# A hybrid attention and state-space layer: the scaling of the gated scan output as a product with a scalar and a row of ones

### What is the reference?

```python
y_f = ssd_scan(xs, dt_f, -jnp.exp(a_log_fwd), bm, cm)
y_b = flip(ssd_scan(flip(xs), flip(dt_b), -jnp.exp(a_log_bwd), flip(bm), flip(cm)))
y = y_f + y_b + d_skip[:, None] * xs
y = y.reshape(b, s, SSM_INNER) * jax.nn.silu(z)
# grouped RMS norm: 2 groups of 256 channels, each with its own factor per row
y = rms_norm(y.reshape(b, s, SSM_GROUPS, SSM_INNER // SSM_GROUPS),
             ssm_norm_g.reshape(SSM_GROUPS, SSM_INNER // SSM_GROUPS))
...
x = x + jnp.concatenate([attn, ssm], axis=-1) @ w_out
hm = rms_norm(x, ln_mlp_g)
x = x + jnp.square(jax.nn.relu(hm @ w_mlp_up)) @ w_mlp_down
```

### What was edited?

Both scalings keep their place, their inputs, their output and their semaphores. Each is now a product of three: the data, the per-row scalar, and a tile of ones that is already in SBUF (`ones_f`, 128x128, f32), read twice over by a stride of zero. The 256 channels are viewed as 2 x 128 for this.

```diff
                     if c is not None:
                         V.wait_ge(a_rs5, c + 1)
-                        V.tensor_scalar(ynb[c % 2][:, 0:256], ya[c % 2][:, 0:256], ss5[:, c, 2:3], None, ALU.mult)
-                        V.tensor_scalar(ynb[c % 2][:, 256:512], ya[c % 2][:, 256:512], ss5[:, c, 3:4], None, ALU.mult).then_inc(v_yn, 1)
+                        for g in range(2):
+                            ins = V.scalar_tensor_tensor(ynb[c % 2][:, g * 256:(g + 1) * 256].rearrange("p (a k) -> p a k", k=128),
+                                                         ya[c % 2][:, g * 256:(g + 1) * 256].rearrange("p (a k) -> p a k", k=128), ss5[:, c, 2 + g:3 + g],
+                                                         bc(ones_f[:], 2, 1, [128, 2, 128]), ALU.mult, ALU.mult)
+                        ins.then_inc(v_yn, 1)
```

### Where does the old version spend its time?

How to read it: one execution, slowest core, us unless ns; L and a number is a source line. 1 busy time by engine, 2 the same in 40 slices (tenths; PEclk the granted TensorE clock), 3 DMA queues, 4 the chain that set the end, 5 groups by cost and what they waited for, 6 DMA issues and landing times.

```text
span 1138.0 us, 21327 instructions; the slowest of 8 cores (1131.9 to 1138.0 us)
## 1 busy us (share of the span) xinstructions
PE 944.0 (83%) x6522; PEld 476.6 (42%) x6522; DVE 665.7 (58%) x1216; ACT 504.8 (44%) x779; POOL 469.8 (41%) x583
## 2 busy tenths in 40 slices
PE   0458988986876786777865988999999999999998
PEld 0124443433544454444531543444444444444443
DVE  5666777751579899999963551525161607070706
ACT  1335555524987897987971663120202030303030
POOL 8234234322686776875850004242415151505050
PEclk9979999997999898998996998999999999999999
DMA  9726555455613443334349435222222222222007
GB/s 152 137 56 119 123 108 111 84 79 86 167 43 84 79 89 74 108 76 101 100 60 178 130 112 74 37 38 38 38 38 37 38 38 38 37 38 38 1 5 292
DMA packets 105230, 93.35 MB, mean 82 GB/s; under 512 B 69280, under 2 KB 88096, under 8 KB 105120
## 3 DMA queue, kind: packets, MB, share of 16 engines
q1 hardware_dynamic: 86608, 68.42, 25.7%
q0 software_dynamic: 18512, 23.56, 14.0%
HBM read 84.98 MB, written 14.81 MB: 88 GB/s over the span
## 4 chain that ended last, share of the span: by engine, by line
PE 49%; DVE 22%; issue 12%; ACT 7%; SPq 3%; DMA 3%; POOL 2%; DVEq 1%; ACTq 0%; POOLq 0%
PE p_psU L1252 20%; PE p_psD L1264 19%; ACT s_PT L923 4%; PE p_ps_l L749 3%; DVE s_zu L991 2%; DVE s_x L1203 2%; DVE s_zu L984 1%; PE p_psQ L362 1%; ACT s_scr L1169 1%; PE p_ps_o L761 1%; DVE s_state L976 1%; SPq L738 1%; ACT s_scrq L431 1%; POOL s_xsw L836 1%; DMA s_xin<-x 1%
## 5 line engine op out<-in xcount | busy, mean ns | idle before, releaser
L1282 DVE TENSOR_TENSOR s_x<-s_x,p_psD 128x512 f32<-128x512 f32 x256 | 176.0, 688 | 269.6 <-PE p_psD L1264 266.8
L923 ACT ACTIVATE s_PT<-p_ps_l 128x1024 bf16<-128x1024 f32 x256 | 248.9, 1020 | 21.3 <-PE p_ps_l L749 18.1
L1273 ACT ACTIVATE s_rl<-p_psU 128x512 bf16<-128x512 f32 x128 | 76.4, 597 | 343.6 <-PE p_psU L1252 339.6
L1252 PE MATMUL p_psU<-s_hT,s_wup 128*128 128x512 bf16 x1024 | 224.2, 381 | 1.6 <-DVE s_hT L1192 1.6
L1264 PE MATMUL p_psD<-s_wdn,s_actT 128*128 128x512 bf16 x1024 | 222.3, 379 | 0.0
L749 PE MATMUL p_ps_l<-s_QT,s_KT 96*128 96x512 bf16 x512 | 164.9, 406 | 60.3 <-ACT s_PT L923 50.6
L1239 POOL TENSOR_TENSOR s_actT<-s_rl 128x512 bf16<-128x512 bf16 x128 | 132.9, 1038 | 121.9 <-ACT s_rl L1273 117.1
L1252 PEld LDWEIGHTS p_psU<-s_hT,s_wup 128*128 128x128 bf16 x1024 | 100.4, 98 | 124.0 <-issue 4.3
L1264 PEld LDWEIGHTS p_psD<-s_wdn,s_actT 128*128 128x128 bf16 x1024 | 100.3, 98 | 120.7
L761 PEld LDWEIGHTS p_ps_o<-s_Vt,s_PT 128*128 128x128 bf16 x2048 | 102.9, 101 | 70.2 <-issue 16.8
L761 PE MATMUL p_ps_o<-s_Vt,s_PT 128*128 128x65 bf16 x2048 | 110.4, 199 | 0.7 <-ACT s_PT L923 0.7
(11 more groups left out here) (189 smaller groups left out, 1327.6 us busy)
## 6 DMA issues: line engine op xcount, KB each, us to landing
s_accb<-accd SPq DMA_DIRECT2D x32, 512.0 KB, 5.1
s_xin<-x SPq DMA_DIRECT2D x16, 512.0 KB, 3.7
s_wup<-w_up POOLq DMA_DIRECT2D x8, 1024.0 KB, 10.6
s_wdn<-w_dn POOLq DMA_DIRECT2D x8, 1024.0 KB, 9.6
s_xt<-x SPq DMA_DIRECT2D x16, 512.0 KB, 3.6
out<-s_x SPq DMA_DIRECT2D x16, 512.0 KB, 2.7
xsc<-s_xst SPq DMA_DIRECT2D x24, 128.0 KB, 4.4
s_wX<-w_in POOLq DMA_DIRECT2D x8, 256.0 KB, 23.3
```

The source lines that it names most:

```text
L923: A.activation(PT[i % NPT][:], ps_l[i % NPL][:], AF.Exp, scale=96 ** -0.5).then_inc(a_E, 1)
L1252: ins = T.matmul(psU[iu % 4][:], lhsT=wup[sl][:, dc, tk(fc)], rhs=hT[:, dc, tb * 512:(tb + 1) * 512], start=dc == 0, stop=dc == 7)
L1273: A.activation(rl[iu % 2][:], psU[iu % 4][:], AF.Relu).then_inc(a_rl, 1)
L1282: V.tensor_tensor(x1[:, t, cs], x1[:, t, cs], psD[n % 4][:], ALU.add).then_inc(v_acc, 1)
```

### How fast was the old version?

| what | value |
|---|---|
| time, median of 3 runs (lowest to highest) | 1137.91 us (1137.73 to 1139.32) |
| the profiled execution's own time | 1139.09 us |
| its span on the slowest core, core 0 | 1138.0 us |
| spans of the 8 cores | 1131.9 to 1138.0 us |
| busy over the span: TensorE, VectorE, ScalarE, GpSimd | 83%, 58%, 44%, 41% |
| granted TensorE clock, 460 to 520 us | 0.94 of full speed |
| busy in the 60 us from 460 to 520 us: TensorE | 46.93 us |
| ... VectorE | 56.45 us |
| ... ScalarE | 51.29 us |
| ... GpSimd | 44.23 us |

### Faster or slower?

Run time went up by 0.54%.

The kernel with the change is slower: the ratio to before is 1.0054, with a 95% interval of 1.004 to 1.0068. On 1137.91 us that is 6.1 us (4.6 to 7.7 us), so about 1144.1 us. The plain medians of 16 runs each, 1144.53 us and 1146.77 us for before, contain runs in which some cores had a lower granted clock; the ratio leaves these out.

The account below looks back on a forecast made before the run. VectorE was taken to set the scan's pace, busy 56.45 of 60 us; 4.5 us more on it, partly absorbed to about 3.5 us, gave 1137.9 + 3.5 = 1141.4 us, range 1136.5 to 1146 us.

Parts of the forecast that it names:

- The wait stays: At the two scalings of each scan chunk, the new form still sits out a GpSimd instruction, as L1040 does.
- 0.14 us per instruction, 4.5 us on VectorE: Each scaling works 0.14 us longer after its wait; 2 instructions x 16 chunks make 4.5 us more on VectorE.
- A part of this is absorbed, so I count about 3.5 us: In the scan, VectorE's some 3.5 us of slack in 60 us absorbs part of the 4.5 us, leaving about 3.5 us.
- The rival: Scalings do not wait for GpSimd: 1.67 us less per chunk, up to 26 us, near 1112 us; chance one in eight.

### Why was the prediction right in its direction and too small in its size?

**The main cause.** The scaling of the scan output stands on VectorE's list in a stretch where VectorE is busy 56.45 of 60 us. In 13 of the 16 chunks each of its two instructions first waits out a GpSimd instruction and then does its work. The change leaves the wait and lengthens the work behind it from 0.15 us to 0.28 us, since a product with a second tensor goes through its 256 columns at half the rate of a product with a scalar alone: 128 columns more cost 136 ns (337 and 473 ns), while 256 columns more cost the plain product 132 ns (344 and 476 ns). The 32 scalings took 3.9 us more in all, and the kernel 6.1 us. That it is this length, and neither the form nor the second operand, was shown from both sides: the old form made twice as long (512 columns) gave a ratio of 1.0055, the same as the change's 1.0054; the new form made half as long (128 columns) gave 1.0004 (0.9995 to 1.0014).

**The wait stays: right.** The prediction took from the sum of squares, which ended 0.29 us after a GpSimd instruction, that the new form would wait too. It did: the median of the 32 instructions is 1260 ns, while the shortest takes 473 ns, and in a chunk on core 0 the pair ended 0.28 us after GpSimd's instruction. By the Trainium skill, page "SBUF — State Buffer", section "SBUF: two separate sides", VectorE and GpSimd share one pair of ports under an exclusive lock, which a VectorE instruction takes either in a mode that uses both ports or with two inputs from SBUF; by that rule old and new form both wait, and the traces agree (2.41 us and 2.67 us for a pair).

**0.14 us per instruction, 4.5 us on VectorE: right.** Measured were 0.26 us per pair where both wait, and 3.9 us over all 32 instructions (39.1 us in place of 35.2 us). The pair's delay also appears on GpSimd, whose instruction between the two scalings went from 1.09 to 1.22 us, as the prediction had said. A small miss: alone, the new instruction takes 473 ns and not the 410 ns of the sum of squares. It costs nothing here, since nearly all of them wait, and what counts is the end after the wait.

**"A part of this is absorbed, so I count about 3.5 us": wrong, and this is the step that failed.** The prediction set the 3.5 us by which VectorE was not busy in 60 us against its 4.5 us, with no working. On the whole nothing was absorbed. In a chunk in which TensorE's clock stayed full in both kernels, the distance from its first mask to that of the next chunk grew from 14.64 to 14.91 us, by all of the pair's 0.27 us. The stretch of the scan, from the first to the last exponential of the decays, grew by 6.4 us (256.0 to 262.4 us, mean of 8 cores) and the kernel by 6.1 us, 1.6 times the direct 3.9 us. With only one of the two scalings changed, a direct delay of at most 2.1 us likewise became 3.6 us (ratio 1.0032, 1.0021 to 1.0043).

The traces show two additions to the direct delay, neither of which the prediction had. The first is TensorE's clock. Where the clock in the same chunk fell to a granted 0.89, it took 15.03 us before (one core of eight) and 15.2 to 15.3 us after (five cores of eight): up to 0.4 us more than at the full clock, in either kernel. Over the scan stretch the granted clock fell from 0.918 to 0.897; at the price of that chunk (0.4 us for 0.11 x 15.3 = 1.7 us of clock lost) the further 6.0 us of clock lost (0.103 x 262.4 less 0.082 x 256.0) are an estimated 1.4 us. The second is a later collision: in one chunk four scalings of the attention's output now ran beside GpSimd's products and took 3.23 us in place of 1.66 us, and this chunk grew by 1.7 us on average, 1.4 us beyond the direct delay. With the 3.6 us that the scalings inside the scan stretch grew, the two come to its 6.4 us; the agreement is rough, as the second chunk had some of the lower clock too. The old form made twice as long showed both again (clock 0.899, no core under 21.3 us in that chunk), and the new form made half as long neither (0.916, four cores at 19.5 us). No run changed the clock or that collision alone, so their shares are read from the traces, and that the longer scalings bring the clock down is shown only by its going along with them.

**The rival, 26 us faster if the new form does not wait: it did not happen, and its size was far too large as well.** A form that really does not wait, the product with a scalar with an added sum over the row, took 0.88 us for the pair in place of 2.12 us on average and made the kernel 11.5 us faster (ratio 0.9899, 0.9885 to 0.9912). Of the 20 us taken from VectorE's list a little over half reached the end. The rival had counted 1.67 us for each of the 16 chunks, though in three of them one or both scalings hardly wait or do not wait at all, and it had nothing for the waits that appear elsewhere: VectorE's waits for TensorE before the first mask of each chunk grew from 2.5 to 8.4 us. In this run's scan stretch VectorE was busy for 87% of the time and ScalarE for 88%, where before it was 91% and 85% (means of 8 cores), so VectorE no longer stood out as the busiest engine.

### What carries over to other kernels?

A VectorE instruction that takes 1356 ns in one place and 344 ns in another is waiting inside; look at where GpSimd's instruction ends, and price a new form by two separate questions: does it still wait, and how long is the work behind the wait. Where it does wait, a shorter form is worth only the difference in that tail, and a form that is slower alone but does not wait can win (0.47 us against 0.34 us alone, 11.5 us faster in the kernel). On an engine that is busy over 90% and trades work with two others, count an added delay at least in full: idle time that consists of waits for those engines is no cushion. And look at TensorE's granted clock before explaining the rest: compare cores that had the same clock in the same stretch, since 0.4 of the 0.67 us that one chunk lost here went with the clock.

### What did the runs show of the hardware that was not expected?

- The product with a scalar that also sums (it appears as TENSOR_SCALAR_CACHE_REDUCE) does not wait for GpSimd: 466 to 479 ns in all 32 cases on core 0, 29 of them wholly inside one GpSimd instruction, against a median of 1356 ns for the plain product of the same 256 columns. By the Trainium skill, page "VectorE: DVE Perf Modes", section "Mode 2×_2P — use both read ports for one tensor", a product with a scalar of f32 data in SBUF reads through both ports and so doubles its rate; this fits the plain form (344 ns for 256 columns, 476 ns for 512), and the summing form behaves like one that reads through a single port (473 ns for 256). Which port it uses was not measured.
- A scalar read from SBUF seems to cost about 0.06 us by itself. The sum of squares, a product of three of the same size with the constant 1.0 as its scalar, takes 410 ns alone; the new scaling takes 473 ns, and so does the summing form, which has the scalar from SBUF but no second tensor. No run changed the scalar alone. The view of 2 x 128 with its stride of zero shows no cost: with plain rows of 128 columns the new form took 337 ns, 136 ns less for 128 columns less (1.06 ns a column), and products of three with plain rows cost the same per column (410 ns for 256 columns, 681 ns for 512).
- The lower clock level of TensorE costs the scan time although VectorE is the busiest engine there: 14.64 and 15.03 us for the same chunk of the unchanged kernel on two cores, at granted clocks of 1.00 and 0.89. TensorE had waited 1.42 us for ScalarE just before the clock fell in this chunk on core 0 with the change, but on core 1 a wait of 1.41 us in the same place was followed by no fall, so what decides it stays open.
